# Layer 1 of a decoder trunk: x transposed during the key and value products, freed slots ahead of x's in the weight ring, queries rotated in token order

## The chip, the cores and the metric

The kernel runs on all 8 cores of one Trainium2 chip. Each core works alone on its own 64 prompt tokens (and the tokens ahead of them that it needs) and its own sequence of 4 sample tokens; nothing is exchanged between cores. The metric is the device time in microseconds of the slowest core. Every core reads all weights of both layers itself, as fp32.

## The reference

Two layers; each is one projection, three mixers, one projection back and a residual. Cut to what matters here:

```
h = rmsnorm(x) * norm_pre                      # 2048 features
z = h @ w_in                                   # q | k | v | gate_A | x_B | gate_B | u | v_C | gate_C
q, k = rope(q), rope(k)                        # 16 query heads, 4 key heads, 64 features each
A = windowed attention with a sink per head (window 128; the sample tokens see a cache of 128)
B = (mean over the last 2/4/8/16 positions - x_B) @ pool_w * pool_scale
C = u * (lower-triangular w_s @ layernorm(v_C) + b_s)
y = concat(A * silu(gate_A), B * silu(gate_B), C * silu(gate_C)) @ w_out
x = x + rmsnorm(y) * norm_post
```

## The kernel before

**Weights.** A layer has 56 units (`NB`) of 128 output columns: keys and values `KV0` = 0 to 3, v_C from `VS0` = 4, queries from `Q0` = 8 (8 units), x_B from `XB0` = 16, u from `U0` = 20, the gates from `GB0` = 24, the output projection from `OUT0` = 40. A unit is loaded as two halves of 512 KB, numbered m = 2n + hf in the text (0 to 111 in a layer). SyncE issues all of them on one queue, in this order. Where a half lands is set by a ring: in layer 0 five buffers `w0` to `w4`; in layer 1 also pieces of tensors that are dead by then, by the table `RAW_FIRST` (halves 0 to 61 of layer 1) and then `RAW_TURN` over and over (13 slots). The slots: 0 to 4 `w`, 5 and 6 the first 128 columns of `x`, 7 in `vn`, 8 and 9 in `mix`, 10 to 14 (`RAW_X`) all of `x` as five slots, 15 to 18 `v_tok`, `vsz`, `w_gates`, `w_pool`. Halves 0 to 6 of layer 1 are loaded during layer 0. `load_half` waits until the slot's last half is used; SyncE works in order, so a half that waits holds all later ones.

**Layer 1.** The tokens are few (68, or 132 and 196 with those ahead), so there are two manners. Halves 0 to 15 (keys, values, v_C) are used directly as fp32: 64 products with 196 columns, four banks at once (the key and value stage), then v_C. From n = `Q0` on (96 halves, m = 16 to 111, the grouped stage) the tokens are the stationary side and 512 weight columns the moving side. For that each half is split: ScalarE copies it to `w_hi` (L1039), VectorE makes `w_lo` = w - `w_hi` (L1333); there are five buffers of each (`HS`), so ScalarE can be five halves ahead of TensorE. `group_half` then makes six matmuls of 512 columns per half (L913 to L915, two of each line). Four units make a group of 512 columns in one bank. The result has tokens on the partitions; ScalarE scales it by the token's 1/rms into `zt` (L1210), and `group_turn` transposes it to features on the partitions four times (L739), from where VectorE takes it.

**Queries before.** After that turn VectorE multiplies by cosines (L1384) and in four pieces of 32 partitions by sines (L1387) into `sq`, later adds both into `q_rot` (prompt, L1411) and in four pieces into `q_smp` (sample, L1416). Two groups of queries.

**x.** The residual x lies with features on the partitions. The last step needs it with tokens there: `x_turn` makes 16 transposes in four sets (side banks 0 and 1), at n = `Q0` and `Q0` + 1, and ScalarE copies the four sets into `x_tok` (L1270), which lies in `h`. Only when the fourth set is in its bank may SyncE load weights over `x` (the wait at L694).

**Order.** Every engine has its instructions written out in one loop over n (`m` on ScalarE and VectorE). Small TensorE jobs (`side_plan`) stand at (unit, step); `A0`, `S0`, `UNIT_EVERY` and the others give the unit at which attention, sample scores and so on take place. Layer 1 has four attention units (one per key head), two units of the loop apart.

Of the kernel before, what the change touches and what calls it, by code (L numbers as in the profile page):

```python
# [30 lines left out]
P = 128  # L31
# [45 lines left out]
RAW_TURN = RAW_X + (7, 2, 3, 4, 0, 1, 8, 9)  # L77
# [14 lines left out]
UNIT_EVERY, EXP_AT, DEN_AT, TURN_AT, VALUE_AT, OUT_AT = (1, 2), (0, 1), (0, 2), (1, 3), (2, 5), (2, 6)  # L92
# [84 lines left out]
def side_plan(l):  # L177
# [18 lines left out]
    at(s0, 15, ("ss", 0))  # L196
# [53 lines left out]
def side_bank(l, kind, i):  # L250
    return {"sc": 0, "sd": 1, "vt": i, "xt": i % 2, "ln": 3 - l, "tp": 2, "ss": 2, "spt": 2, "spv": 3, "pm": (i + 1 - l) % 2, "sg": i % 2}.get(kind, 3)
# [13 lines left out]
def program(nc, xt, w_units, cos_t, sin_t, mask_t, smask_t, inv_t, wmask_t, tri_t, ident_t, g_pre_t, g_post_t, g_row,  # L265
            kc, vc, kc_rows, vc_rows, state_t, sink_t, ssink_t, pool_w, pscale_t, ln_g, ln_b, wt_t, wts_t, bs_t,
            y_out, k_out, v_out, pool_out, vn_out, nk_s, nv_s):
    with ExitStack() as ctx:
# [21 lines left out]
        x_tok = h[0:NF[1], :, :].rearrange("p t n -> p (t n)")[:, 0:D]  # L290
# [62 lines left out]
        with ExitStack() as second:  # L353
# [10 lines left out]
        w += [mix_flat[:, KT * NF[1] + i * HK * P:KT * NF[1] + (i + 1) * HK * P].rearrange("p (t c) -> p t c", c=P) for i in range(2)]  # L364
# [18 lines left out]
        w_landed = [sem(f"w_landed{j}") for j in range(RAW4)]  # L383
# [6 lines left out]
        k_swapped, q_swapped = sem("k_swapped"), sem("q_swapped")  # L390
        group_done, zt_ready, h2_hi_ready, h2_ready = sem("group_done"), sem("zt_ready"), sem("h2_hi_ready"), sem("h2_ready")
# [165 lines left out]
        def _(sp):  # L557
# [45 lines left out]
            def load_half(l, n, hf):  # L603
# [41 lines left out]
            for l in range(DEPTH):  # L645

                late = (RAW1 + 1) // 2
                for n in range(NB):
# [41 lines left out]
                    if l == DEPTH - 1 and 2 * n == RAW_FIRST.index(RAW_X[0]):  # L690

                        for q in range(4):
                            b, turn = SIDE[(l, "xt", q)]
                            sp.wait_ge(side_full[b], turn + 1)  # L694
                        used(sp, l, *divmod(max(m for m, v in enumerate(RAW_FIRST) if v in (5, 6)), 2))
# [35 lines left out]
        def _(pe):  # L731
            pe.wait_ge(set_up, 2)
            for l in range(DEPTH):
# [36 lines left out]
                def rms_turn(_):  # L770
# [4 lines left out]
                    return pe.matmul(o[0:nf + XB_LEAD, 1:2], rms[0:1, f - XB_LEAD:NCOL], ident[0:1, 0:1], start=True, stop=True)  # L775
# [19 lines left out]
                def scores(u, e):  # L795
# [3 lines left out]
                    evacuated(pe, l, Q0 + 2 * g + 1)  # L799
# [117 lines left out]

                def group_turn(q):
# [974 lines left out]
```

## Time and profile before

| | us |
|---|---|
| median of 2 runs | 547.76 (546.84 to 548.68) |
| the profiled execution | 547.71 |
| its span on the slowest core (7) | 545.9 |
| spans of cores 0 to 7 | 537.5, 543.0, 534.8, 542.6, 540.4, 545.9, 539.0, 545.9 |
| busy on core 7: TensorE, VectorE, ScalarE | 518.6, 407.3, 364.9 |
| matmuls of layer 1's grouped stage on core 7 | 370.8 to 538.0 |

A page of the profile shows one execution on the slowest core. A matmul's end is modelled, so TensorE counts as busy while it is fed slowly: the rate at which matmuls start says more. "DMA share" is the busy share of the core's 16 DMA engines in a stretch, GB/s what they moved. The granted TensorE clock was 0.992 to 0.998 of full on all cores.

### The profile page before, as it was taken

The numbers are of one execution on the slowest core, as the hardware profiler recorded it, in microseconds if no ns is written. First come the engines' busy times: TensorE is split into PE (matmuls) and PEld (weight loads), VectorE is DVE, ScalarE is ACT, GpSimd is POOL, SyncE is SP. The second block draws the span as 40 slices with busy tenths as digits, with TensorE's granted clock in tenths as the row PEclk, the third lists the DMA queues.
The fourth block names the chain that finished last, engine by engine and source line by source line (L and its number), as shares of the span: only waits on it lengthen the run. The fifth ranks groups of instructions, "written<-read, shape, count | busy, mean of one in ns | idle before, by whom it ended". The sixth has DMA issues, their size and how long they took to land.

```text
span 545.9 us, 9095 instructions; the slowest of 8 cores (534.8 to 545.9 us)
## 1 busy us (share of the span) xinstructions
PE 518.6 (95%) x3270; PEld 440.6 (81%) x3270; DVE 407.3 (75%) x753; ACT 364.9 (67%) x672; POOL 0.9 (0%) x11
## 2 busy tenths in 40 slices
PE   6999999999999999998999999999979799999984
PEld 6999999988888899998999999997545355666542
DVE  1888578967998767877665766656989877698785
ACT  3787588777677765565655554566656878688772
POOL 0000000000000000000000000000000000000000
PEclk9999999999999999999999999999999999999999
DMA  7987899967766799999999881495999999999992
GB/s 178 300 248 180 220 214 262 261 177 188 171 171 157 141 202 235 213 265 259 270 245 293 252 221 57 103 271 182 247 318 332 318 331 339 337 240 292 330 275 50
DMA packets 47028, 127.50 MB, mean 234 GB/s; under 512 B 8632, under 2 KB 16376, under 8 KB 46912
## 3 DMA queue, kind: packets, MB, share of 16 engines
q1 hardware_dynamic: 46752, 126.75, 83.5%
q8 instruction: 26, 0.43, 0.3%
q10 hardware_dynamic: 232, 0.18, 0.2%
q14 instruction: 18, 0.15, 0.1%
HBM read 125.66 MB, written 1.77 MB: 233 GB/s over the span
## 4 chain that ended last, share of the span: by engine, by line
PE 58%; DMA 16%; DVE 13%; ACT 6%; issue 4%; SPq 1%; DVEq 0%; ACTq 0%
PE z L934 16%; PE z L939 10%; DMA w<-in_w_units 8%; DVE w_lo L1333 7%; PE z L931 7%; DMA x<-in_w_units 5%; PE z L913 4%; PE z L915 4%; PE z L914 4%; DMA vn<-in_w_units 4%; ACT w_hi L1039 4%; PE z L937 3%; PE z L938 3%; PE side L739 2%; PE side L744 1%
## 5 line engine op out<-in xcount | busy, mean ns | idle before, releaser
L1333 DVE TENSOR_TENSOR w_lo<-w,w_hi 128x1024 fp32r<-128x1024 f32 (+1 forms) x147 | 178.1, 1219 | 67.9 <-ACT w_hi L1039 66.3
L939 PE MATMUL z<-hs,w_lo 128*128 128x196 f32 (+3 forms) x768 | 200.9, 262 | 0.0
L934 PE MATMUL z<-hs,w_hi 128*128 128x392 f32 (+1 forms) x640 | 196.6, 371 | 0.8 <-DVE w_lo L1333 0.7
L1039 ACT ACTIVATE w_hi<-w 128x1024 fp32r<-128x1024 f32 (+1 forms) x147 | 153.6, 1051 | 46.1 <-DMA w<-in_w_units 20.7
L939 PEld LDWEIGHTS z<-hs,w_lo 128*128 128x128 f32 x768 | 147.1, 192 | 0.0
L934 PEld LDWEIGHTS z<-hs,w_hi 128*128 128x128 f32 x640 | 120.3, 188 | 6.5 <-issue 5.8
L913 PE MATMUL z<-w_hi,h 128*68 128x512 f32 (+1 forms) x128 | 52.3, 408 | 4.9 <-DVE w_lo L1333 4.9
L1333 DVE TENSOR_TENSOR w_lo<-x,w_hi 128x1024 fp32r<-128x1024 f32 x35 | 42.0, 1221 | 11.8 <-ACT w_hi L1039 11.3
L914 PE MATMUL z<-w_lo,h 128*68 128x512 f32 (+1 forms) x128 | 50.3, 393 | 0.0
L915 PE MATMUL z<-w_hi,h 128*68 128x512 f32 (+1 forms) x128 | 50.3, 393 | 0.0
L1039 ACT ACTIVATE w_hi<-x 128x1024 fp32r<-128x1024 f32 x35 | 36.8, 1058 | 17.7 <-DMA x<-in_w_units 11.0
L937 PE MATMUL z<-hs,w_hi 128*128 128x324 f32 (+1 forms) x128 | 39.5, 308 | 4.1 <-DVE w_lo L1331 3.9
L934 PE MATMUL z<-mix_late,w_hi 128*128 128x392 f32 x128 | 38.4, 363 | 1.9 <-DVE mix_late L1339 1.9
L938 PE MATMUL z<-hs,w_hi 128*128 128x324 f32 (+1 forms) x128 | 38.7, 303 | 0.0
L1049 ACT ACTIVATE zl<-z 128x196 f32<-128x196 f32 (+1 forms) x48 | 15.8, 329 | 26.5 <-PE z L939 26.0
L913 PEld LDWEIGHTS z<-w_hi,h 128*68 128x68 f32 (+1 forms) x128 | 17.9, 140 | 17.9 <-DVE w_lo L1333 6.8
L939 PE MATMUL z<-mix_late,w_lo 128*128 128x196 f32 x128 | 32.3, 252 | 0.0
L937 PEld LDWEIGHTS z<-hs,w_hi 128*128 128x128 f32 x128 | 24.7, 193 | 4.7 <-DVE w_lo L1331 4.1
L915 PEld LDWEIGHTS z<-w_hi,h 128*68 128x68 f32 (+1 forms) x128 | 17.9, 140 | 11.7
L913 PE MATMUL z<-w_hi,mix 128*68 128x512 f32 x64 | 25.4, 396 | 1.9 <-DVE w_lo L1333 1.9
L1073 ACT ACTIVATE prob<-prob,sm 128x192 f32<-128x192 f32 x32 | 14.3, 448 | 19.2 <-DVE sm L1523 19.1
L934 PEld LDWEIGHTS z<-mix_late,w_hi 128*128 128x128 f32 x128 | 24.1, 188 | 2.2 <-DVE mix_late L1339 2.2
(220 smaller groups left out, 753.9 us busy)
## 6 DMA issues: line engine op xcount, KB each, us to landing
w<-in_w_units SPq DMA_DIRECT2D x151, 512.0 KB, 7.7
x<-in_w_units SPq DMA_DIRECT2D x39, 512.0 KB, 14.1
mix<-in_w_units SPq DMA_DIRECT2D x16, 512.0 KB, 12.9
vn<-in_w_units SPq DMA_DIRECT2D x9, 512.0 KB, 12.6
x<-in_xt SPq DMA_DIRECT2D x7, 324.0 KB, 10.1
w_gates<-in_w_units SPq DMA_DIRECT2D x4, 512.0 KB, 12.3
w_pool<-in_w_units SPq DMA_DIRECT2D x2, 512.0 KB, 8.9
w<-in_w_units SPq DMA_DIRECT2D x2, 256.0 KB, 8.0
```

The lines of the kernel that those rows point to most:

```text
L913: pe.matmul(o, hi, w_h, start=(k == 0), stop=False)
L914: pe.matmul(o, hi, w_l, start=False, stop=False)
L915: mm = pe.matmul(o, lo, w_h, start=False, stop=(k == KT - 1))
L931: return pe.matmul(out, w[LANDS[(l, n, hf)][0]][:, j, :], rhs(None), start=(i == 0), stop=(i == KT - 1))
L934: pe.matmul(out, hi, rhs(None), start=(i == 0), stop=False)
L937: pe.matmul(out, hi, rhs(0), start=(i == 0), stop=False)
L938: pe.matmul(out, hi, rhs(1), start=False, stop=False)
L939: return pe.matmul(out, lo, rhs(0), start=False, stop=(i == KT - 1))
L1039: act.activation(w_hi[WHERE[(l, n, hf)]][:, c:HK, :], w[slot][:, c:HK, :], ACT.Copy).then_inc(w_hi_ready, 1)
L1049: act.activation(zl[:, n % 2, 0:c], Z[n % NZ][:, c:2 * c], ACT.Copy).then_inc(lo_ready, 1)
L1073: act.activation(prob[:, u % 2, hp, :], prob[:, u % 2, hp, :], ACT.Exp, bias=sm[:, u % 2, 2, hp:hp + 1], scale=SCALE, accum_out=sm[:, u % ...
L1333: dve.tensor_tensor(w_lo[WHERE[at]][:, c:HK, :], w[LANDS[at][0]][:, c:HK, :], w_hi[WHERE[at]][:, c:HK, :].bitcast(F32), ALU.subtract).then ...
```

## The change

Three parts, all in layer 1.

1. **x is turned earlier, and the ring is laid out anew.** `x_turn` stands in the key and value stage, at steps 4, 8, 12 and 15, each set after its own four tiles of x. ScalarE copies three sets before the root of the sum of squares and the fourth behind the copies to `h2`. `x_tok` moves from `h` to the end of `mix`; the two slots in `mix` go, and three slots in `h` (`RAW_H`) come. Slots 5 and 6 are not used again, five halves in x's slots follow at m = 15, and 14 slots turn in `RAW_TURN`.
2. **Queries are rotated in token order.** `rotate_queries` on VectorE multiplies the bank itself (68 tokens x 512) by cosines into `zt` and by sines into `sq` (two pieces), with tables that are turned on TensorE and scaled by 1/rms on ScalarE once; `query_turn` adds both in TensorE's accumulation (8 products with the identity, in the middle of the group, n = 14 and 18); ScalarE copies to `q_rot`, VectorE copies four pieces to `q_smp`. ScalarE's copy to `zt` is gone for these two groups.
3. **Times in the loop.** Attention starts at unit 17 and has three units between (before: 20 and two); sample scores go to bank 3, the values' bank; the layer norm of v_C goes from unit 11 to 27 and 28.

```diff
-RAW1, RAW2, RAW3, RAW4 = 5, 10, 15, 19
-RAW_X = (10, 11, 12, 13, 14)
-RAW_FIRST = (5, 6, 7, 15, 18, 16, 17, 2, 3, 4, 0, 1, 8, 9, 5, 6, 7, 18, 17, 2, 3, 4, 0, 1, 8, 9) + 2 * (RAW_X + (7, 17, 2, 3, 4, 0, 1, 8, 9))
+RAW1, RAW2, RAW3, RAW4, RAW5 = 5, 8, 13, 17, 20
+RAW_X, RAW_H = (8, 9, 10, 11, 12), (17, 18, 19)
+RAW_FIRST = ((5, 6, 7, 13, 16, 14, 15, 2, 3, 4, 0, 1, 7, 16, 15) + RAW_X + (2, 3, 4, 0, 1, 7, 16, 15) + RAW_H + RAW_X + (2, 3, 4, 0, 1)
...
-        for q in range(4):
-            at(Q0 + q // 2, 8 * (q % 2), ("xt", q))
+        for q in range(4):
+            at(KV0, min(4 * q + 4, KT - 1), ("xt", q))
...
                 def x_turn(q):
 
-                    pe.wait_ge(x_ready, (DEPTH - 1) * KT)
+                    pe.wait_ge(x_ready, 4 * q + 4)
...
+                def query_turn(q):
+
+                    n = Q0 + 4 * q
+                    pe.wait_ge(q_parts_ready, q + 1)
+                    evacuated(pe, l, VS0 + 2 + q)
+                    for j in range(4):
+                        for i in range(2):
+                            mm = pe.matmul(turned(n + j), q_parts[i][:, j * P:(j + 1) * P], ident[0:nf, 0:nf], start=(i == 0), stop=(i == 1))
+                        mm.then_inc(z_ready, 1)
...
+                def copy_queries(n):
+
+                    projected(act, l, n)
+                    t = n - Q0
+                    act.activation(q_rot[:, t // 2:t // 2 + 2, 0, :, :], turned_group(n)[:, :, 0:CB].rearrange("p (g e) n -> p g e n", e=2),
+                                   ACT.Copy).then_inc(q_copied, 1)
...
+                def rotate_queries(n):
...
+                    dve.tensor_tensor(a, z, c, ALU.mult)
+                    for i in range(2):
+                        to, of = slice(i * HD // 2, (i + 1) * HD // 2), slice((1 - i) * HD // 2, (2 - i) * HD // 2)
+                        ins = dve.tensor_tensor(b[:, :, to], z[:, :, of], d[:, :, of], ALU.mult)
+                    ins.then_inc(q_parts_ready, 1)
```

**Where instructions stand, before and after.** On SyncE's queue, from half 12 of layer 1 on (before):

```order
L620 DMA mix<-in_w_units 128x1024 [waits x_ready] x2
L620 DMA x<-in_w_units 128x8x128 [waits kv_used] x2
L620 DMA vn<-in_w_units 128x1024 [waits kv_used]
L620 DMA w_pool<-in_w_units 128x1024 [waits kv_used]
L620 DMA w_gates<-in_w_units 128x1024 [waits kv_used]
L620 DMA w<-in_w_units 128x1024 [waits z_ready]
...
L620 DMA mix<-in_w_units 128x1024 [waits half_used]
L620 DMA mix<-in_w_units 128x1024 [waits z_ready]
L620 DMA x<-in_w_units 128x1024 [waits side_full1,side_full0,z_ready]
L620 DMA x<-in_w_units 128x1024 x4
```

The same place in the changed kernel:

```order
L627 DMA vn<-in_w_units 128x1024 [waits kv_used]
L627 DMA w_pool<-in_w_units 128x1024 [waits kv_used]
L627 DMA w_gates<-in_w_units 128x1024 [waits kv_used]
L627 DMA x<-in_w_units 128x1024 [waits side_full1,side_full0,kv_used]
L627 DMA x<-in_w_units 128x1024 x4
L627 DMA w<-in_w_units 128x1024 [waits z_ready]
...
L627 DMA h<-in_w_units 128x1024 [waits z_ready]
L627 DMA h<-in_w_units 128x1024 x2
L627 DMA x<-in_w_units 128x1024 [waits z_ready]
L627 DMA x<-in_w_units 128x1024 [waits w_split] x4
```

The loads over x (behind the wait for `side_full`, x's fourth set) were halves 26 to 30 and are halves 15 to 19; seven halves stood in freed slots ahead of the w buffers, now three do.

On ScalarE, at the end of the key and value stage's norm (before, then changed; `mix<-side` there is the copy to `x_tok`):

```order
L1177 ACTIVATE sq<-x 128x196 [waits x_sum_done]
L1063 ACTIVATE rms<-side,eps 128x196 [waits side_full3]
L1186 ACTIVATE h<-h 128x4x84 [waits h_ready]
L1186 ACTIVATE h<-h 128x4x84 x3
L1193 ACTIVATE vz<-z 128x196 [waits z_ready,out_done]
```

```order
L1214 ACTIVATE sq<-x 128x196 [waits x_sum_done]
L1222 ACTIVATE mix<-side 68x512 [waits side_full0]
L1222 ACTIVATE mix<-side 68x512 [waits side_full1]
L1222 ACTIVATE mix<-side 68x512 [waits side_full0]
L1093 ACTIVATE rms<-side,eps 128x196 [waits side_full3]
L1230 ACTIVATE h<-h 128x4x84 [waits h_ready]
L1230 ACTIVATE h<-h 128x4x84 x3
L1222 ACTIVATE mix<-side 68x512 [waits side_full1]
L1238 ACTIVATE vz<-z 128x196 [waits z_ready,out_done]
```

Three copies moved ahead of the root and one ahead of the first evacuation.

On VectorE, around the first group of queries (before, then changed; `w_lo` rows are splits of halves):

```order
L1333 TENSOR_TENSOR w_lo<-x,w_hi 128x1024 [waits w_hi_ready] x3
L1384 TENSOR_TENSOR sq<-z,cos 128x272 [waits evac_done,z_ready]
L1387 TENSOR_TENSOR sq<-z,sin 32x272 x4
L1333 TENSOR_TENSOR w_lo<-x,w_hi 128x1024 [waits w_hi_ready]
L1333 TENSOR_TENSOR w_lo<-vn,w_hi 128x1024 [waits w_hi_ready]
L1411 TENSOR_TENSOR q_rot<-sq 128x2x128 [waits own_v]
L1416 TENSOR_TENSOR q_smp<-sq 64x2x4 x4
L1333 TENSOR_TENSOR w_lo<-w_gates,w_hi 128x1024 [waits w_hi_ready]
```

```order
L1379 TENSOR_TENSOR w_lo<-h,w_hi 128x1024 [waits w_hi_ready]
L1465 TENSOR_TENSOR zt<-z,cos 68x512 [waits group_done,side_free3]
L1468 TENSOR_TENSOR sq<-z,sin 68x8x32 x2
L1379 TENSOR_TENSOR w_lo<-h,w_hi 128x1024 [waits w_hi_ready] x2
L1379 TENSOR_TENSOR w_lo<-x,w_hi 128x1024 [waits w_hi_ready] x5
L1435 COPY q_smp<-z 64x2x4 [waits q_copied,evac_done,z_ready]
L1435 COPY q_smp<-z 64x2x4 x3
L1379 TENSOR_TENSOR w_lo<-w,w_hi 128x1024 [waits w_hi_ready]
```

Ten instructions of a group became seven, the first three of them ahead of the turn.

## Rows read from the trace of the kernel before

**Rows 1.** Spans and granted clock, two cores.
```profile
core 2: 534.8 us, clock 0.997
core 7: 545.9 us, clock 0.992
```
**Rows 2.** SyncE's queue: waiter, releaser: us, times, longest.
```profile
SPq L694 <- PE side L739: 10.2, 1, 10.2
```
**Rows 3.** SyncE in order of time, core 7: start, us until the last.
```profile
365.25 2.13 SPq L620 DMA_DIRECT2D mix<-in_w_units  x2
377.70 2.37 SPq L620 DMA_DIRECT2D x<-in_w_units  x5
```
**Rows 4.** Stretches, core 7: busy by engine, clock, DMA share, GB/s.
```profile
355.00:373.00 18.00, 18.00 (x156) 17.26 (x155) 10.09 (x26) 11.21 (x25) 0.00 (x0) 1.00 0.93 297
373.00:379.00 6.00, 6.00 (x35) 3.84 (x34) 2.82 (x3) 5.93 (x11) 0.00 (x0) 1.00 0.07 12
...
387.00:425.00 38.00, 31.91 (x144) 18.43 (x143) 33.54 (x57) 25.93 (x33) 0.00 (x0) 1.00 1.01 315
...
470.00:531.00 61.00, 57.93 (x256) 33.91 (x254) 50.70 (x50) 46.81 (x54) 0.00 (x0) 1.00 0.98 282
```
**Rows 5.** Line L915 alone, core 7 then core 2: PE (x), PEld (x2 per half).
```profile
387.20:424.70 37.50, 15.74 (x41) 5.74 (x40) 1.00 1.01 315
424.70:468.50 43.80, 15.70 (x41) 5.51 (x40) 1.00 0.99 328
468.50:510.50 42.00, 23.61 (x61) 8.27 (x60) 1.00 0.99 279
510.50:538.10 27.60, 13.24 (x33) 4.59 (x32) 0.94 0.73 223
...
385.50:419.10 33.60, 15.80 (x41) 5.72 (x40) 1.00 1.02 330
...
504.60:527.00 22.40, 12.82 (x33) 4.40 (x32) 1.00 0.61 197
```
**Rows 6.** Stretches, all engines (PE, PEld, DVE, ACT), core 2 then core 7.
```profile
385.50:419.10 33.60, 31.03 (x143) 18.29 (x141) 32.80 (x57) 24.35 (x32) 0.00 (x0) 1.00 1.02 330
...
387.20:424.70 37.50, 31.41 (x141) 18.10 (x140) 33.08 (x55) 25.63 (x32) 0.00 (x0) 1.00 1.01 315
```
**Rows 7.** ScalarE in order of time, core 7: halves 26 and 30.
```profile
382.04 1.06 ACT L1039 ACTIVATE w_hi<-x 128x1024 fp32r<-128x1024 f32 x1 [0.23 <-DMA x<-in_w_units]
...
389.78 1.06 ACT L1039 ACTIVATE w_hi<-x 128x1024 fp32r<-128x1024 f32 x1 [0.21 <-DMA x<-in_w_units]
```
**Rows 8.** Key and value stage, core 7: TensorE's last halves, ScalarE's root.
```profile
349.32 2.82 PE L931 MATMUL z<-h,w_gates 128*128 128x196 f32 x16
351.98 6.64 PE L931 MATMUL z<-h,w 128*128 128x196 f32 x50
...
349.52 0.42 ACT L1063 ACTIVATE rms<-side,eps 128x196 f32<-128x196 f32 x1 [4.33 <-PE side L752]
```
**Rows 9.** VectorE by line and shape: busy us, mean ns, idle before.
```profile
L1387 DVE TENSOR_TENSOR sq<-z,sin 32x272 f32<-32x272 f32 x8 | 3.5, 437 | 0.2
...
L1416 DVE TENSOR_TENSOR q_smp<-sq 64x8 f32<-64x8 f32 x8 | 1.3, 160 | 0.1
...
L1384 DVE TENSOR_TENSOR sq<-z,cos 128x272 f32<-128x272 f32 x2 | 0.9, 432 | 0.0
L1411 DVE TENSOR_TENSOR q_rot<-sq 128x256 f32<-128x256 f32 x2 | 0.8, 420 | 0.0
L1695 DVE SCALAR_TENSOR_TENSOR vn<-vn,mv,lnp 128x512 f32<-128x512 f32 x1 | 0.8, 752 | 0.1
...
L1744 DVE TENSOR_TENSOR zt<-z,g_tok 68x512 f32<-68x512 f32 x1 | 0.7, 687 | 0.0
```
**Rows 10.** TensorE in order of time, core 7: three small jobs.
```profile
370.46 0.60 PE L739 MATMUL side<-ident,x 128*68 128x128 f32 x4
370.82 0.47 PE L913 MATMUL z<-w_hi,h 128*68 128x512 f32 x1
...
385.64 0.41 PE L739 MATMUL z<-ident,zt 68*128 68x68 f32 x4
```
**Rows 11.** ScalarE by line and shape: the copies to `x_tok`.
```profile
L1270 ACT ACTIVATE h<-side 68x512 f32<-68x512 f32 x4 | 2.1, 580 | 0.0
```

More of the change, by code:

```diff
@@ L713, in _ @@
                             continue
+                        if l == DEPTH - 1 and m == RAW_FIRST.index(RAW_X[0]):
+                            for q in range(4):
+                                b, turn = SIDE[(l, "xt", q)]
+                                sp.wait_ge(side_full[b], turn + 1)
+                            used(sp, l, *divmod(max(m for m, v in enumerate(RAW_FIRST) if v in (5, 6)), 2))
                         c = m + (m > 0)
@@ L774, in rms_turn @@
                     pe.matmul(o[0:nf, 0:1], rms[0:1, f:NCOL], ident[0:1, 0:1], start=True, stop=True)
-                    return pe.matmul(o[0:nf + XB_LEAD, 1:2], rms[0:1, f - XB_LEAD:NCOL], ident[0:1, 0:1], start=True, stop=True)
+                    pe.matmul(o[0:nf + XB_LEAD, 1:2], rms[0:1, f - XB_LEAD:NCOL], ident[0:1, 0:1], start=True, stop=True)
+                    for i, v in enumerate((cos, sin)):
+                        mm = turn(o[0:nf, (i + 1) * HD:(i + 2) * HD], v[0:HD, f:NCOL])
+                    return mm
                 def v_turn(i):
@@ L994, in _ @@
                         group_half(n, 0)
-                        if n % 4 == 0 and 0 < q <= group(OUT0):
+                        if n % 4 == 0 and 2 < q <= group(OUT0):
                             group_turn(q - 1)
+                        if n % 4 == 2 and 0 < q <= 2:
+                            query_turn(q - 1)
                         group_half(n, 1)
@@ L1181, in _, with turn_out @@
                 else:
+                    def turn_out(q):
+                        side.wait_full("xt", q)
+                        side.freed(act.activation(x_tok[:, q * 4 * P:(q + 1) * 4 * P], side.bank("xt", q)[0:nf, :], ACT.Copy), "xt", q)
+                    for q in range(3):
+                        turn_out(q)
                     root("xsum", rms[:, kv0:NCOL], side.bank("xsum", 0)[:, kv0:NCOL])
@@ L1266, in _ @@
                         side.freed(act.activation(mixes[l][:, 8 + g, 0:nf], side.bank("pm", g)[:, 0:nf], ACT.Copy, scale=pscale[:, g:g + 1]), "pm", g)
-                    for q in range(4):
-                        if l == DEPTH - 1 and m == Q0 + q // 2:
-                            side.wait_full("xt", q)
-                            side.freed(act.activation(x_tok[:, q * 4 * P:(q + 1) * 4 * P], side.bank("xt", q)[0:nf, :], ACT.Copy), "xt", q)
                     j = m - TURN_LN[l][0]
@@ L1662, in _ @@
                         split(l, m + LEAD[l], 0)
+                    if l and m in (Q0 + 4, Q0 + 8):
+                        rotate_queries(m - 4)
                     if l == 0 and WIN_AT <= m < WIN_AT + 4:
```

107 lines of the change are left out of this document (59 added, 48 removed).

## The prediction, made before the changed kernel was run

> **What bounds the kernel now.** I read the spans first, then SyncE's waits, then stretches of the busiest part, then the order of time around them. All eight cores do the same work, yet core 2 ends at 534.8 and core 7 at 545.9 us [rows 1]; the metric is core 7's. TensorE's clock is near full on both, so the 11 us come from elsewhere. SyncE's queue has one wait at the line that lets weights over x: 10.2 us, once, until the fourth set of `x_turn` is in its bank [rows 2]. In order of time: halves 24 and 25 are issued from 365.25 to 367.38, then nothing until 377.70, when five halves go over x [rows 3]. What was under way drains: the DMA share falls from 0.93 (297 GB/s) to 0.07 (12 GB/s) between 373 and 379, then stands at 1.01 (315 GB/s) [rows 4]. So core 7's loads are bandwidth-bound on both sides of a hole of about 6 us, and the first half behind the hole reaches ScalarE at 382.04, the fourth after it at 389.78 [rows 7].
>
> Now TensorE's rate, from the windows of the line L915 (two matmuls of six per half, so 40 per 20 halves). Halves 26 to 45 take 37.5 us on core 7 and 33.6 on core 2; halves 46 to 65 take 43.8; 66 to 95 take 42.0, 1.40 per half; the last sixteen 27.6 on core 7 and 22.4 on core 2 [rows 5]. Which engine bounds halves 26 to 45? On core 2 VectorE is busy 32.80 of 33.60 us: it is the bound. On core 7 it has the same work, 33.08, in 37.50 [rows 6]: 4.4 us are waits that core 2 doesn't have, and the loads run at full share there. So core 7 is late by its transfers, core 2 by VectorE.
>
> **Part 1, x earlier and the new ring.** The sixteen transposes cost TensorE 1.5 us in four sets (0.36 from start to start, 370.46 to 370.82 [rows 10]) whether they stand in front of the grouped stage or in the key and value stage: zero net. ScalarE's four copies of 580 ns [rows 11] move too: three go into the 4.33 us that it sits idle before the root [rows 8]; 1.74 us of copies fit there. TensorE's third set waits for ScalarE's first copy to free bank 0; that bank is full at step 4 and asked for again at step 12, 8 x 1.33 us later (below), so the wait is free. The root comes about 1 us later because TensorE itself is pushed back by the sets; the fourth copy and v_C's products stand behind it, and TensorE has some 2.7 us of products left after the root's 349.52 + 0.42 until v_C [rows 8]. If this cover failed the price would be that same 1 us.
>
> The gate. The stage's last half is two steps of eight matmul records; the half ahead of it took 349.32 to 351.98, so a step is 1.33 us; the last step starts at 351.98 + 1.33 = 353.3 and the stage ends at 354.64 [rows 8]. The fourth set is now ahead of the last step, and four sets push all by 4 x 0.36 = 1.4: the bank is full at 355. Call it 355.3 with the semaphore. Of the grouped stage's halves only three stand ahead of the gate, not eleven. Behind it come 15 to 19 over x. The first after the gate took 382.04 - 377.70 = 4.34 us from issue to ScalarE [rows 3, 7]; so half 15 is there at 359.6. From then on the queue need never stop: the x slots, then `w` as v_C's products end. At 297 GB/s a half of 524,288 bytes takes 1.77 us [rows 4], so half 26 lands at 359.6 + 11 x 1.77 = 379.1, against 382.04: 2.9 us earlier. Half 30 then lands at 386.2 against 389.78, and the lead is about 3.6. Why only that, when a hole of 6 us closes? Because before, halves 15 to 19 landed earlier than they will now: the hole moves forward and shrinks. The lead survives only while the halves up to 26 take less than (382.04 - 359.6) / 11 = 2.04 us each, 257 GB/s. That is the point from which this part loses. The nearest rows, 297 and 315, are above it; those of the tail, 282 and 223 [rows 4, 5], lie on both sides, and 223 belongs to a stretch in which the queue runs dry.
>
> In the Trainium skill, "HBM Reference" (the text under its table) says that two NeuronCores share a domain, and that each gets about 358 GB/s with both streaming. An estimate from that figure is 1.46 us a half, half 26 at 375.7, a lead of over 6 us. No stretch here reaches it: 328 and 330 GB/s are the most [rows 5].
>
> What the lead is worth: halves 26 to 45 took 37.5 us on core 7. Fed on time, the next bound is one of the engines. VectorE's 33.08 [rows 6] falls by 2.1 (part 2) and 0.7 (part 3) to 30.3, so it stops being the bound. TensorE: 20 x 1.40 = 28.0 for the halves' matmuls alone and 31.41 by its busy sum with the small jobs [rows 5, 6]; the query turns add 2.4 (part 2), so 30.4 to 33.8. I take 33.0, near the upper end because the small jobs are in the busy sum: **-4.5 us**. The ends are -3.7 and -7.1; if the lead isn't there, 0.
>
> **Part 2, queries in token order.** VectorE, per group before: 0.43 + 4 x 0.44 + 0.42 + 4 x 0.16 = 3.25 us [rows 9]. After: one product of 68 x 512, not in this trace; the nearest row is L1744 of that shape, 0.69. Two more of half that width: between 0.35 and 0.69 each, taken 0.43 by the 272-column rows. Four copies of the `q_smp` kind, 0.64. Sum 2.2, so 1.0 us less per group, **2.1 in both**, already inside the sum above. ScalarE: two copies to `zt` leave, and two of the same bank's size come in their place: zero. TensorE: four transposes of 0.1 us each (0.41 busy for four records at 385.64 [rows 10]) become eight products; each is fp32 with 68 columns. Bounds: 8 x 0.1 = 0.8, and 8 x 0.41 = 3.3 if each took what that row's four take. I take 1.6 (two records for each product), 1.2 more than before per group, 2.4 in both: inside the 33.0. At the dear end it is 5.8 in both, and halves 26 to 45 take 36.4. The turned tables cost TensorE two small turns, at most 0.3 us, on its path: **+0.3**. A new wait comes in: TensorE's products wait for `q_parts_ready`, and `rotate_queries` stands on VectorE in front of the next two splits. Its three operations (1.55 us) delay the next split by as much, against four later operations that no longer stand there (1.8) and up to five split halves ahead of TensorE (5 x 1.40 = 7 us): covered. If the halves are late and the buffers empty, it is 1.5 us per group. Further, ScalarE's copy to `q_rot` stands behind a split of a half, and the first scores wait for it: up to 0.9 us where halves are late.
>
> **Part 3, times.** The layer norm (four operations of 752 ns, 3.0 us [rows 9]) leaves halves 22 to 26, where 0.7 of it falls in the window of halves 26 to 45 on core 7, and goes to 54 to 57. VectorE has room there: halves 46 to 65 take 43.8 us on core 7, against 20 x 1.40 = 28 for the matmuls alone [rows 5]; the rest is attention, pooling and their chains, which leave TensorE waiting on every core. Three units between the heads instead of two spread the same chains over halves 34 to 58, with more products between a score and its use. What that gains is unknown: 0, or at most 10.8 if this window ran like the 33.0 of the one before it. The gain is offset by 3.0 us of norm on VectorE. I take **-1.3**, near the lower end, because the chain per head is unchanged and bank 3 now is shared with the values.
>
> **The rest.** Halves 66 to 95 are at TensorE's rate: **0**. The last sixteen take 27.6 on core 7 and 22.4 on core 2 [rows 5]; that stretch is fed at 223 GB/s and late by loads. Loads that come 4 to 6 us earlier and products that come as much earlier meet as before: **0**. Sum: +0.3 - 4.5 - 1.3 = -5.5. The profiled execution took 547.71 (span 545.9 and 1.8 around it) against a median of 547.76. 545.9 - 5.5 + 1.8 = 542.2; with 0.3 for the spread between cores, since another core may now be last, **542.5 us**.
>
> **Rivals.** *No gain, 546 to 549.* One way is the dear end of the turns (36.4 + 1.5 for the wait: 545.9 - 1.1 + 1.5 + 0.3 + 1.8 = 548.4). The other: loads are a resource that the cores share: if core 7 moves its bytes earlier and its neighbour does too, both get less, and the last half lands when it did. For it: 101% share, and a tail late by loads on core 7 only. Against: the hole of 6 us is idle time, and 6 us at 12 GB/s are lost for good. *Slower, 549 to 553.* The mechanism is the gate in SyncE's in-order queue: seven halves in freed slots stood ahead of the `w` slots, now three do and the x gate holds all else. It decides at 2.04 us per half; at 2.5 half 26 is at 359.6 + 27.5 = 387.1, 5 us late, and halves 16 to 26 wait as well: 547.7 + 1.5 to + 5. For it: SyncE's issues in that stretch wait for v_C's products. Against: 297 GB/s in 355 to 373. *Faster, 534 to 537.* The 4.4 us of waits, VectorE's relief of 2.1, and the tail's lateness (27.6 - 22.4 = 5.2) all go: 545.9 - 4.5 - 2.1 - 5.2 + 1.8 = 535.9. For it: core 2 does it at 534.8 already.
>
> **Chances.** Forecast 0.63, no gain 0.18, slower 0.10, faster 0.09. Range: leaving out the fastest case and most of the slower one gives 538 to 549. About 2% (536.8 and 558.7) is what a measurement of this kernel can tell from no change: faster 0.09, within 0.88, slower 0.03.
>
> **What would show it.** SyncE's wait at the gate for `side_full` gone or under 3 us, and ended about 355; no stretch with a DMA share under 0.5 between 355 and 382; half 26 at ScalarE near 379; halves 26 to 45 near 33 us on core 7; 46 to 65 near 42.5; 66 to 95 at 42.0; and core 7's lead over before still there at the end. The prediction is wrong if half 26 comes after 382, or if the lead at half 66 is gone at the last half: then the loads as a whole set the end, not the hole.

## The result and the profile after

The changed kernel took **552.05 us** (median of 11 runs, 550.02 to 553.13) against 547.46 us (10 runs, 546.09 to 549.59) of the kernel before in the same series: ratio 1.0074 with a 95% interval of 1.0054 to 1.0094. It is slower, by about 4 us (by the ratio), and lies above the upper end of the range (549.0). It stays within the 2% that the prediction named as what a measurement of this kernel can tell from no change; the interval above is narrower and clear of 1. (Some medians further below contain executions in which single cores were disturbed, cores 2 and 3 in the profiled one of parts 1 and 2; the ratios leave such executions out.)

The spans of the profiled execution say first that another core ends last: core 2, which was the fastest with 534.8 us [rows 1]. Core 7, the slowest before, has nearly its old span. The granted clock is lower on both.

```profile
core 2: 549.6 us, clock 0.985
...
core 7: 547.2 us, clock 0.990
```

SyncE's wait at the gate over x, 10.2 us before [rows 2], is now this row (waiter, releaser: us, times, longest):

```profile
SPq L719 <- PE side L746: 1.4, 1, 1.4
```

In the order of SyncE's queue on core 7 (start, us until the last of the row) the three halves in freed slots go out at 343.14 and as below, 5.8 and 6.1 us apart, each behind a step of the key and value stage, and the first over x at 356.87:

```profile
348.89 0.33 SPq L627 DMA_DIRECT2D w_pool<-in_w_units  x1
354.97 0.33 SPq L627 DMA_DIRECT2D w_gates<-in_w_units  x1
356.87 4.63 SPq L627 DMA_DIRECT2D x<-in_w_units  x5
```

Two stretches of core 7 with all engines (PE, PEld, DVE, ACT, POOL, then clock, DMA share, GB/s), first of the changed kernel:

```profile
343.00:357.00 14.00, 14.00 (x90) 13.84 (x89) 7.48 (x20) 6.81 (x19) 0.00 (x0) 1.00 0.27 90
357.00:383.00 26.00, 26.00 (x193) 22.36 (x192) 15.59 (x35) 18.74 (x39) 0.00 (x0) 1.00 0.94 266
```

and of the kernel before:

```profile
343.00:357.00 14.00, 14.00 (x94) 14.00 (x93) 7.62 (x22) 6.67 (x19) 0.00 (x0) 1.00 0.72 165
357.00:383.00 26.00, 26.00 (x188) 21.55 (x187) 16.03 (x29) 19.12 (x35) 0.00 (x0) 1.00 0.72 236
```

The hole at 373 to 379 [rows 4] is gone, and the loads between 343 and 357 fell from 165 to 90 GB/s instead: the hole moved forward.

Now TensorE's rate, by the line of two matmuls of six (L915 before, L928 now), for halves 26 to 45, 46 to 65 and the last sixteen. Core 7 of the changed kernel, then core 2:

```profile
388.60:428.30 39.70, 15.88 (x41) 5.74 (x40) 1.00 1.00 335
428.30:474.30 46.00, 16.34 (x40) 5.79 (x40) 0.93 0.88 273
...
516.20:539.30 23.10, 12.77 (x33) 4.41 (x32) 1.00 0.74 212
...
388.10:431.30 43.20, 16.54 (x41) 6.02 (x40) 0.92 1.01 333
431.30:477.50 46.20, 16.31 (x40) 5.89 (x40) 0.93 0.84 271
```

Against [rows 5]: halves 26 to 45 take 2.2 us more on core 7 and 9.6 more on core 2; 46 to 65 take 2.2 more on core 7; 66 to 95, left out here, take 42 us as before; the last sixteen take 4.5 less on core 7. So the time went into halves 26 to 65. Who is waited for there is in the waits of TensorE on core 7 from 390 to 460 us:

```profile
PE side L746 <- DVE ps L1602: 4.0, 1, 4.0
PE side L834 <- DVE sms L1587: 2.5, 1, 2.5
PE z L746 <- ACT zt L1254: 1.6, 1, 1.6
```

In TensorE's order of time (two places):

```profile
421.95 0.40 PE L928 MATMUL z<-w_hi,h 128*68 128x512 f32 x1
424.80 0.44 PE L834 MATMUL side<-pt,v_tok 128*64 128x128 f32 x4 [2.46 <-DVE sms L1587]
...
434.24 0.40 PE L928 MATMUL z<-w_hi,h 128*68 128x512 f32 x1
438.64 0.66 PE L746 MATMUL side<-ident,ps 128*128 128x128 f32 x2 [4.01 <-DVE ps L1602]
438.95 0.78 PE L926 MATMUL z<-w_hi,h 128*68 128x512 f32 x1
```

The first wait, at half 44, is that of head 0's values: they go into bank 3, and bank 3 now holds the sample scores until VectorE has read them. The second, at half 49, is that of the turn of the sample probabilities. Before the change the same turn waited 0.5 us on core 7:

```profile
PE side L739 <- DVE ps L1550: 0.5, 1, 0.5
```

VectorE isn't short of time in either wait, it does other things first (core 7, order of time):

```profile
420.40 1.23 DVE L1379 TENSOR_TENSOR w_lo<-x,w_hi 128x1024 fp32r<-128x1024 f32 x1
421.54 1.73 DVE L1529 TENSOR_TENSOR ext<-ext 128x396 f32<-128x396 f32 x4
423.31 1.22 DVE L1379 TENSOR_TENSOR w_lo<-x,w_hi 128x1024 fp32r<-128x1024 f32 x1
424.45 0.29 DVE L1587 CUSTOM_DVE_ANT_0 ps<-side,smask 128x132 f32<-128x132 f32 x1
...
434.44 1.23 DVE L1379 TENSOR_TENSOR w_lo<-w,w_hi 128x1024 fp32r<-128x1024 f32 x1 [1.97 <-ACT w_hi L1069]
435.58 0.64 DVE L1541 TENSOR_TENSOR mix<-ext,inv 128x128 f32<-128x128 f32 x4
436.26 0.51 DVE L1544 TENSOR_TENSOR mix<-mix,ext 128x256 f32<-128x256 f32 x2
436.69 1.22 DVE L1379 TENSOR_TENSOR w_lo<-w,w_hi 128x1024 fp32r<-128x1024 f32 x1
437.82 0.15 DVE L1598 TENSOR_TENSOR sms<-sms,ess 128x1 f32<-128x1 f32 x1
```

The read of the sample scores (0.29 us) stands behind two splits and the window sums; the sample probabilities (0.6 us from L1598 to L1602) behind a split, the window means and a second split. These splits are for halves that TensorE needs two to four halves later. The first split ahead of the probabilities was itself late: VectorE sat idle for 1.97 us before it, until ScalarE had made its `w_hi` (the note in brackets at 434.44). The last input of the probabilities was ready from 431.9 on (ScalarE's L1168 starts at 431.73 and takes 0.19). So they stood behind a wait for another engine, and not only behind work.

The third reading is the clock. Core 7 around the second wait (PE, PEld, DVE, ACT, POOL, clock, DMA share, GB/s):

```profile
430.00:434.60 4.60, 4.60 (x25) 2.67 (x22) 2.59 (x4) 4.60 (x13) 0.00 (x0) 1.00 1.00 311
434.60:438.60 4.00, 0.03 (x1) 0.00 (x0) 3.90 (x12) 1.70 (x2) 0.00 (x0) 0.89 1.03 381
438.60:444.80 6.20, 6.16 (x21) 3.23 (x22) 1.90 (x5) 1.40 (x3) 0.00 (x0) 0.52 0.97 344
```

TensorE does 21 instructions in 6.2 us behind the wait, where it did 25 in 4.6 ahead of it: the granted clock stands at 0.5 (1.2 GHz instead of 2.4) for those 6 us. The shorter wait at half 44 didn't do that on cores 0 and 7; on the six others it did, longest on core 2, where the wait was 3.2 us:

```profile
424.00:426.00 2.00, 0.76 (x6) 0.43 (x8) 1.97 (x6) 0.00 (x0) 0.00 (x0) 0.55 1.01 365
426.00:428.00 2.00, 2.00 (x8) 1.08 (x9) 0.58 (x1) 0.00 (x0) 0.00 (x0) 0.50 1.06 322
```

Halves 36 to 45 take 26.9 us on core 2 and 23.4 on core 7; that is what makes core 2 the slowest in this execution. Hence **theory A**: the loss is two handovers from VectorE to TensorE that the third part made late, each with the lower clock behind it. Rivals: **B**, the ring (too few halves ahead of the gate); **C**, the new query path; **D**, TensorE would wait for splits anyway, and the handovers only show it.

### The profile page after: what moved, and what is told of

The parts are those of the page before. It is cut to its first block and busy times, and to the rows that moved or that the text cites. A ratio compares the mean times of both kernels' runs of the same rounds, so it can differ in the third digit from the quotient of the medians.

```text
span 549.6 us, 9141 instructions; the slowest of 8 cores (542.9 to 549.6 us)
## 1 busy us (share of the span) xinstructions
PE 524.9 (96%) x3296; PEld 447.4 (81%) x3296; DVE 405.0 (74%) x747; ACT 364.1 (66%) x674; POOL 0.9 (0%) x11
## 3 DMA queue, kind: packets, MB, share of 16 engines
HBM read 125.66 MB, written 1.77 MB: 232 GB/s over the span
## 5 line engine op out<-in xcount | busy, mean ns | idle before, releaser
L926 PE MATMUL z<-w_hi,h 128*68 128x512 f32 (+1 forms) x128 | 53.5, 418 | 0.6 <-DVE w_lo L1379 0.6
L927 PE MATMUL z<-w_lo,h 128*68 128x512 f32 (+1 forms) x128 | 51.8, 405 | 0.0
L928 PE MATMUL z<-w_hi,h 128*68 128x512 f32 (+1 forms) x128 | 51.7, 404 | 0.0
L1379 DVE TENSOR_TENSOR w_lo<-x,w_hi 128x1024 fp32r<-128x1024 f32 x34 | 41.1, 1221 | 10.3 <-ACT w_hi L1069 9.8
L1069 ACT ACTIVATE w_hi<-x 128x1024 fp32r<-128x1024 f32 x34 | 35.7, 1059 | 16.2 <-PE z L928 8.6
L928 PEld LDWEIGHTS z<-w_hi,h 128*68 128x68 f32 (+1 forms) x128 | 18.5, 145 | 12.4 <-issue 1.4
L926 PEld LDWEIGHTS z<-w_hi,h 128*68 128x68 f32 (+1 forms) x128 | 18.5, 144 | 12.5 <-issue 3.3
L1103 ACT ACTIVATE prob<-prob,sm 128x192 f32<-128x192 f32 x32 | 14.3, 448 | 19.0 <-DVE sm L1575 18.9
L927 PEld LDWEIGHTS z<-w_lo,h 128*68 128x68 f32 (+1 forms) x128 | 18.6, 145 | 9.6 <-issue 0.8
L928 PE MATMUL z<-w_hi,mix 128*68 128x512 f32 x64 | 25.2, 394 | 0.0
```

The costliest lines, as they stand in the source:

```text
L926: pe.matmul(o, hi, w_h, start=(k == 0), stop=False)
L927: pe.matmul(o, hi, w_l, start=False, stop=False)
L928: mm = pe.matmul(o, lo, w_h, start=False, stop=(k == KT - 1))
L1069: act.activation(w_hi[WHERE[(l, n, hf)]][:, c:HK, :], w[slot][:, c:HK, :], ACT.Copy).then_inc(w_hi_ready, 1)
L1103: act.activation(prob[:, u % 2, hp, :], prob[:, u % 2, hp, :], ACT.Exp, bias=sm[:, u % 2, 2, hp:hp + 1], scale=SCALE, accum_out=sm[:, u % ...
L1379: dve.tensor_tensor(w_lo[WHERE[at]][:, c:HK, :], w[LANDS[at][0]][:, c:HK, :], w_hi[WHERE[at]][:, c:HK, :].bitcast(F32), ALU.subtract).then ...
```

## The experiments

In the table are the durations of four stretches, worked out from the starts of the halves' first matmuls in each profiled execution: the least and the most over the cores, in us. The ratio is to the kernel before on the same chip. The row of parts 1 and 2 has cores 4 to 7. The runs were taken on several chips, on which the median of the kernel before was 547.5 to 548.8 us, so times are compared by the ratios.

| kernel | median us | ratio (95%) | 26-35 | 36-45 | 46-55 | last 16 |
|---|---|---|---|---|---|---|
| before | 547.46 | 1 | 16.9-18.7 | 16.5-18.9 | 23.3-24.2 | 22.2-27.5 |
| changed | 552.05 | 1.0074 (1.0054-1.0094) | 16.3-17.0 | 22.7-26.9 | 24.2-25.7 | 22.2-23.1 |
| changed, again | 551.87 | 1.0068 (1.0043-1.0093) | 16.3-16.6 | 22.6-26.2 | 24.2-25.7 | 22.2-22.3 |
| part 1 alone | 544.84 | 0.9938 (0.9909-0.9967) | 16.8-17.4 | 16.5-17.6 | 23.2-23.9 | 22.2-22.4 |
| part 2 alone | 554.63 | 1.0100 (1.0067-1.0133) | 16.4-17.7 | 22.9-25.8 | 22.3-22.4 | 22.2-24.2 |
| part 3 alone | 562.1 | 1.0144 (1.0068-1.0219) | 15.7-20.6 | 23.3-25.0 | 24.3-25.5 | 22.2-25.1 |
| parts 1 and 2 | 549.03 | 1.0020 (0.9986-1.0055) | 16.8-17.1 | 20.3-23.9 | 22.3-22.4 | 22.2-23.8 |
| changed, read first | 547.30 | 0.9976 (0.9947-1.0006) | 16.3-17.3 | 18.8-21.0 | 24.2-25.6 | 22.2-23.4 |
| changed, probabilities first | 545.97 | 0.9954 (0.9919-0.9988) | 16.3-16.6 | 22.7-25.0 | 18.6-18.7 | 22.2-23.9 |
| changed, both first | 543.02 | 0.9889 (0.9852-0.9925) | 16.3-17.6 | 18.8-20.7 | 18.6-18.7 | 22.2-24.5 |
| changed, wait filled | 550.14 | 1.0009 (0.9983-1.0034) | 16.3 | 22.6-24.8 | 22.8 | 22.2-25.3 |
| both first, old ring | 544.39 | 0.9939 (0.9918-0.9960) | 16.3-20.5 | 18.9-23.1 | 18.6-18.7 | 22.2-25.1 |
| both first, old queries | 542.67 | 0.9899 (0.9869-0.9929) | 14.9-18.3 | 19.0-19.6 | 18.6-18.7 | 22.2-22.7 |
| both first, norm early | 542.30 | 0.9884 (0.9848-0.9920) | 17.5-20.4 | 18.8-20.4 | 18.6-18.7 | 22.2-23.7 |

### Each part alone

**Part 1 alone**, on the kernel before (with the waits and the slots in `mix` and `h` that go with it, and the four `x_turn` sets in the key and value stage):

```diff
-RAW_X = (10, 11, 12, 13, 14)
+RAW_X, RAW_H = (8, 9, 10, 11, 12), (17, 18, 19)
...
-            at(Q0 + q // 2, 8 * (q % 2), ("xt", q))
+            at(KV0, min(4 * q + 4, KT - 1), ("xt", q))
```

> Part 1 alone (x turned in the key and value stage, new ring); queries and times in the loop as before. Theory A (the loss comes from the times): the two long waits of TensorE at halves 44 and 49 (2.5 to 3.3 and 4.2 us on the changed kernel) are not here, halves 36 to 45 take 17 to 18 us as before and not 22.7 to 26.9, halves 26 to 45 take 33 to 34 us on all cores, the last sixteen halves 22.2 to 23: 543 to 546 us. Theory B (the loss comes from the ring, since only three halves instead of seven stand ahead of x's gate): halves come later and the time is that of the changed kernel, 550 us or more.

Measured 544.84 us, ratio 0.9938: faster, as theory A has it. B falls: the ring gains 0.6%. Only a part of the gain is where the prediction put it: halves 26 to 45 take 33.9 to 34.4 us on all cores, near what core 2 took with VectorE busy all the time [rows 6], and 34.2 on core 7 instead of 37.4. The other part is in the last sixteen (22.4 at most; 27.5 on core 7 before), where the prediction had nothing. What disappears is the lateness of single cores.

**Part 2 alone**:

```diff
-                            own.mark(dve.tensor_tensor(turned_q[1][a:a + 32], z[b:b + 32], ...
+                        dve.wait_ge(q_copied, t // 4 + 1)
...
+                    if l and m in (Q0 + QCOPY, Q0 + 4 + QCOPY):
+                        copy_queries(m - QCOPY)
```

> Part 2 alone (queries rotated in token order); ring and times as before. Theory A: VectorE has 2 us less in halves 26 to 45, TensorE 2.5 us more of its own; where TensorE waited for splits that cancels: 546 to 548.5 us, same as before. Theory C (the loss comes from the query turn and the waits around it): 550 us or more, with waits of TensorE at the turns of the first groups.

Measured 554.63 us, ratio 1.0100, against theory A's "same". Halves 36 to 45 take 22.9 to 25.8 us. It has one long wait, at half 39. On core 4 (its slowest), by the waits of TensorE (the profile names no releaser for it, "issue"):

```profile
PE side L842 <- issue: 6.0, 1, 6.0
```

L842 are the sample scores, at unit 19. They need `q_smp`, which VectorE copies at its own unit 19, behind ScalarE's `copy_queries`, and both behind splits of halves that are not there yet (VectorE, core 4, order of time; TensorE starts the scores at 418.17, as the copies end):

```profile
416.24 1.23 DVE L1373 TENSOR_TENSOR w_lo<-x,w_hi 128x1024 fp32r<-128x1024 f32 x1 [1.10 <-ACT w_hi L1067]
417.38 0.69 DVE L1429 COPY q_smp<-z 64x8 f32<-64x8 f32 x4
```

The same kind of handover, then, made by part 2. The changed kernel doesn't have this wait; part 3 puts the sample scores at unit 20, which gives the copy more time. C is right for this part alone, though the wait isn't at the query turns where C expected it, and not for the changed kernel, whose waits are two others. So what the parts cost doesn't add: +1.0% and +1.4% for parts 2 and 3 alone, -0.6% for part 1, and +0.7% for all three.

**Part 3 alone**:

```diff
-UNIT_EVERY, EXP_AT, ... = (1, 2), ...
+UNIT_EVERY, EXP_AT, ... = (1, 3), ...
...
-"tp": 2, "ss": 2, "spt": 2
+"tp": 2, "ss": 2 + l, "spt": 2
```

> Part 3 alone (attention from unit 17 and three units apart, sample scores in bank 3, layer norm late). Theory A: both long waits of TensorE are here (values of head 0 for bank 3, about 2.5 us; sample probabilities, about 4 us), with the granted clock at the lower level behind them: 4 to 8 us over the kernel before, 551 to 556 us. Theories B and C: no such loss, 545 to 548 us.

Measured 562.1 us as a median of six, and a ratio of 1.0144, which rests on three executions (554.79, 554.85 and 558.64 us) and has the widest interval here: slower, but by how much is uncertain. Both waits are there without parts 1 and 2. Core 1, the slowest, has these rows:

```profile
PE side L739 <- DVE ps L1550: 4.0, 1, 4.0
...
PE side L821 <- DVE sms L1535: 2.8, 1, 2.8
```

**Parts 1 and 2**, the times as before:

> Parts 1 and 2, times as before. Theory A: what the prediction had for these two parts without the third, halves 26 to 45 near 33 us, 46 to 65 as before (43.8), the last sixteen 22.2 to 23: 541.5 to 544.5 us. Theories B and C: 550 us or more.

Measured 549.03 us, ratio 1.0020: neither. The wait for the sample scores of part 2 alone is in it too (4.5 us on core 4, 2.4 on core 1), which the expectation had left out.

### The two handovers

One operation of VectorE is moved (**read first**):

```diff
+                    if l and m == S0[l] + l:
+                        sample_read()
                     if l and m == SUMS_AT[0]:
                         window_sums()
```

> The changed kernel with one operation of VectorE moved: the read of the sample scores (0.29 us) stands ahead of the window sums and of a split, not behind them, so that bank 3 is free before head 0's values need it. Theory A (the waits for VectorE's place in its order are the loss): the 2.5 to 3.3 us wait at half 44 goes and with it the lower clock behind it, 2.5 to 6 us less in halves 36 to 45 (22.7 to 26.9 before, 19 to 20.5 expected), 546 to 549 us. Theory D (TensorE only waits there for what it would wait for anyway a little later, since splits are behind): halves 36 to 55 take the same in sum, 48 to 52 us, and the time stays at 550 to 553.

547.30 us, ratio 0.9976. Halves 36 to 45 fall to 18.8 on three cores, 3.9 us less than the 22.7 of the changed kernel's best cores, where the wait itself was 2.3 us. The other 1.6 fit the lower clock that those cores had behind it; no run parts them for this wait. Halves 46 to 55 keep their 24 to 25.6 us.

The three operations for the sample probabilities ahead of the first split of their unit (**probabilities first**):

```diff
+                    if l and m == SPROB_AT[l]:
+                        sample_probs()
                     if l:
                         split(l, m + LEAD[l], 0)
```

> The changed kernel with VectorE's three operations for the sample probabilities (0.6 us) ahead of the split at m = 24, not behind two splits and the window means. Theory A: the 4.0 to 4.2 us wait at half 49 goes, halves 46 to 55 take 20 to 21 us instead of 24.2 to 25.7, time 547 to 549 us. Theory D: the same time goes into waits for splits behind it, 550 to 553 us.

545.97 us, ratio 0.9954. Halves 46 to 55 take 18.6 or 18.7 us on every core instead of 24.2 to 25.7. That is a larger gain than was expected (20 to 21 us).

**Both first**:

> Both moves. Theory A: no wait of TensorE over 1.8 us in halves 36 to 55, no stretch at the lower clock, halves 26 to 45 near 35 us and 46 to 65 near 41, the last sixteen 22 to 24: 541.5 to 545 us, faster than the kernel before. Theory D: 549 us or more.

**543.02 us**, ratio 0.9889 (0.9852 to 0.9925): faster than the kernel before by 1.1%, than the changed one by 1.8% (0.9889 / 1.0074). Theory D falls: the waits did not come back as waits for splits. Its slowest core, 1, shows only these waits from 390 to 460 us:

```profile
PE z L746 <- ACT zt L1254: 1.3, 1, 1.3
...
PE side L834 <- DVE sms L1587: 0.3, 1, 0.3
```

and in VectorE's order the probabilities now stand in front of the split, 0.6 us in all, with time enough:

```profile
433.12 1.22 DVE L1379 TENSOR_TENSOR w_lo<-w,w_hi 128x1024 fp32r<-128x1024 f32 x1
434.26 0.15 DVE L1598 TENSOR_TENSOR sms<-sms,ess 128x1 f32<-128x1 f32 x1
...
435.00 1.23 DVE L1379 TENSOR_TENSOR w_lo<-w,w_hi 128x1024 fp32r<-128x1024 f32 x1
```

### The clock by itself

To part the wait from the clock behind it, the wait was kept and filled with 16 products of ones that nobody reads (**wait filled**):

```diff
                     o = side.bank("spt", 0)
+                    for _ in range(16 * l):
+                        pe.matmul(o[:, 0:P], ones[:, :], ones[:, 0:P], start=True, stop=True)
                     pe.wait_ge(sprob_ready, l + 1)
```

> The changed kernel with 16 products of ones (about 0.23 us each, 3.7 us) in the sample's turn, ahead of TensorE's wait for the sample probabilities at half 49, into the bank that this job owns; the wait's end is not changed by them. If the loss is the wait plus the lower clock behind it: the granted clock stays at 1.00 from 434 to 446 us and halves 46 to 55 take 1.5 to 3 us less (22.5 to 24), time 548.5 to 551 us. If the lower clock costs nothing since TensorE is not the limit there: halves 46 to 55 stay at 24.2 to 25.7 us.

550.14 us, ratio 1.0009 against 1.0074, the intervals apart: faster with more work. TensorE's order on core 7, and its two stretches, during and behind the wait:

```profile
433.13 0.40 PE L930 MATMUL z<-w_hi,h 128*68 128x512 f32 x1
433.36 3.73 PE L851 MATMUL side<-ones 128*128 128x128 f32 x32
437.44 0.44 PE L746 MATMUL side<-ident,ps 128*128 128x128 f32 x2 [0.34 <-DVE ps L1604]
```

```profile
432.50:438.50 6.00, 5.66 (x42) 4.60 (x40) 5.04 (x15) 2.68 (x3) 0.00 (x0) 1.00 0.96 348
438.50:445.00 6.50, 6.50 (x37) 3.76 (x36) 4.05 (x10) 4.47 (x9) 0.00 (x0) 1.00 0.99 251
```

The turn of the sample probabilities (437.44) starts 4.31 us after the last product of the halves (433.13), about as long as in the changed kernel (4.40), but the granted clock stays at 1.00, and TensorE does 37 instructions in 6.5 us. Halves 46 to 55 take 22.8 us on all cores instead of up to 25.7. So of the 6.8 us that the move of the probabilities brings on core 7 (25.5 - 18.7), about 4.1 are the wait and 2.7 (25.5 - 22.8) the clock. On cores 4 and 5 of the changed kernel the clock came back sooner, and these halves took 24.2 us there, only 1.4 over the 22.8.

### What the parts are worth once the handovers are right

**Old ring** (parts 2 and 3, both operations first, x turned and the ring as before):

> Parts 2 and 3 with both of VectorE's operations moved ahead, but the ring and the turn of x as before. Theory A (the ring gives an even supply of halves and takes the waits out of the last sixteen): the hole of 6 us in the loads is back, halves 26 to 35 take 17 to 18.5 us on cores whose loads are late (16.3 with the new ring), the last sixteen 24 to 27 on two or more cores; 546 to 549 us, 0.6 to 1.0% slower than with all three parts and both moves. Theory E (the ring is worth nothing once the times are right): 541.5 to 544.5 us.

544.39 us, ratio 0.9939 against 0.9889. SyncE's wait at the gate is back (core 6, the slowest), and behind it the half-empty stretch:

```profile
SPq L699 <- PE side L744: 10.2, 1, 10.2
```

```profile
367.00:373.00 6.00, 6.00 (x55) 5.77 (x54) 5.08 (x12) 5.74 (x12) 0.00 (x0) 1.00 1.00 272
373.00:381.00 8.00, 8.00 (x54) 5.97 (x53) 4.00 (x7) 4.28 (x8) 0.00 (x0) 1.00 0.50 200
```

Halves 26 to 35 take 20.5 us on that core, and the last sixteen 25.1 on core 3. This is less of a loss than was expected: 544.39 us lies in the range given for a ring that is worth nothing (541.5 to 544.5), only one core took over 24 us in the last sixteen, and the two intervals of the ratios (0.9918 to 0.9960 and 0.9852 to 0.9925) overlap a little. Part 1 alone (0.9938) shows a gain of about 0.6%; here it is 0.5%, in the same direction and near the edge of what these runs can tell.

**Old queries** (parts 1 and 3, both operations first):

> Parts 1 and 3 with both of VectorE's operations moved ahead, queries rotated as before. If the rotation in token order pays here (VectorE's 2 us less in halves 26 to 45 against TensorE's 2.6 us more): 26 to 45 take longer than the 35.1 us of the version with all three parts, 543 to 546. If it costs what TensorE has more and VectorE is not the bound any more with the layer norm gone from there: halves 26 to 45 take 32.5 to 34 us and the time is 540 to 542 us.

542.67 us, ratio 0.9899: no different from 0.9889. The rotation in token order is worth nothing in time that these runs can tell. Neither branch of the expectation was met. Halves 26 to 45 take 34.3 us on three cores, less than the 35.1 with all three parts, since TensorE has no query turns of 1.7 us; on the five others they take 35.1 to 37.7, with waits for ScalarE's `zt` and for splits (2.8 and 2.7 us on core 4, against 0.5 and none with all parts). In the time the two come out even.

This run against part 1 alone (0.9899 and 0.9938) is also the worth of part 3 with its two operations in the right place: 0.4%, the intervals overlapping.

**Norm early** (all parts, both first, `LN_AT` back to (11, 11)):

> All three parts and both moves, the layer norm of v_C back at unit 11. Prediction's term (3.0 us of VectorE leave halves 22 to 26 and what follows): if VectorE is the bound there, halves 16 to 35 take 2 to 3 us more than 14.8 + 16.3, 544 to 546 us; if not, no change, 541.5 to 544 us.

542.30 us, ratio 0.9884. Halves 26 to 35 take 17.5 us and more, where they took 16.3 on most cores, with a wait of 2.4 us for a split on the slowest core. The move of the norm gains 1.2 us there; that is 0.2% of the time, less than these intervals can tell, and the ratio is the same.

The changed kernel itself was measured again on one of the chips:

> The changed kernel itself, as the measure for the others on this chip: 550 to 553 us, 0.5 to 1.0% over the kernel before.

551.87 us, ratio 1.0068, as expected.

## Why the prediction was wrong, step by step

- **The step that failed** is part 3: "I take -1.3 ... because the chain per head is unchanged and bank 3 now is shared with the values". The sharing was named and not priced, and no wait for it or for the sample probabilities was in the sum. Halves 36 to 55 cost 48.9 us on core 7 (23.4 + 25.5) against 42.4 before (18.9 + 23.5), and 38.6 (19.9 + 18.7) with the two operations of VectorE moved. The question that wasn't asked is which VectorE instruction frees the bank, and what stands ahead of it: two splits and the sums. The same holds for the sample probabilities, which moved from unit 23 to 24 on VectorE while their reader stayed at unit 25: its wait was 0.5 us before and 4.0 after. Both can be read from the order of instructions.
- **The price of a wait.** Every wait was priced at its length. The two handovers cost some 10 us of the kernel's time (1.0074 against 0.9889). On core 7 they are 10.3 us of halves 36 to 55 (48.9 - 38.6): 6.5 are the waits themselves and about 2.7 the lower clock behind the second.
- **Halves 26 to 45** were forecast at 33.0 us and measured 39.7 on core 7. Without the waits the best cores reach 35.1 (16.3 + 18.8), 2.1 above the forecast, with 0.5 us of waits in TensorE from 390 to 460 us: TensorE's own work is the bound there, and it was put too low. Attention now starts three units earlier, which may be what it has more; no run parts it.
- **Halves 46 to 65**: forecast 42.5, measured 46.0 on core 7, and 39.2 to 40.4 without the waits (39.9 on core 7). Here the third part pays more than 1.3 us; only the handovers took it back.
- **The gate.** Its wait under 3 us (measured 1.4) and the hole's going were right, and it opened as forecast (22.4 us after the start of the key and value stage on core 7, 22.3 by the prediction). The size wasn't: half 15 took 6.4 us from issue to landing, not 4.3, the eleven halves behind it 1.88 us each, not 1.77, and half 26 landed at 383.9 on core 7, not at 379.1, past the 382 that the prediction named as a sign of being wrong. Counted from the start of the key and value stage on the same core it's 49.4 us, 49.0 before: no lead, though the halves kept well under the 2.04 us at which the prediction had the lead end; the first transfer took it. On core 1 it's 46.1 against 49.1. Short stretches did move more than the 330 GB/s that the prediction had as the most (381 GB/s in the 4.0 us of the second wait). (Of the grouped stage's halves, m = 16 and up, none stands ahead of the gate now and ten did before; the prediction's "three" and "eleven" are a miscount that no sum uses.)
- **The last sixteen halves** were put at 0, as "late by loads" and shifting along. They took 23.1 instead of 27.6 us on core 7. Here the faster rival's term (5.2 us) was nearly the right one, and part 1 alone has it too (22.4 us on core 7).
- **The costs of the operations** held. The products of the cosines took 684 ns (0.69 forecast), those of the sines 409 (0.43), the copies 162 (0.16):

```profile
L1468 DVE TENSOR_TENSOR sq<-z,sin 68x256 f32<-68x256 f32 x4 | 1.5, 409 | 0.0
L1465 DVE TENSOR_TENSOR zt<-z,cos 68x512 f32<-68x512 f32 x2 | 1.4, 684 | 0.0
L1435 DVE COPY q_smp<-z 64x8 f32<-64x8 f32 x8 | 1.3, 162 | 0.1
```

  A query turn took 1.7 us (1.6 forecast). The sets of x cost TensorE 0.44 us each in the key and value stage, 0.36 before; what that stage got longer by (1.6 us on all cores, 0.3 of it with part 2 alone, as forecast for the turned tables) halves 16 to 25 got shorter by (14.8 instead of 16.4).
- **The rivals.** "Slower" had the sign and the wrong mechanism: the halves behind the gate came at 1.88 us, and halves 26 to 35 took 16.3 us on core 7, not more than before. "No gain" named the waits of VectorE only through the query turns.
- The forecast of 542.5 us is, within 0.5, what the kernel gives once the two operations stand elsewhere (543.02). That doesn't save it: it is luck, since errors of opposite sign are in it. On core 7 of that kernel halves 26 to 45 take 36.3 us (33.0 forecast), 46 to 65 take 39.9 (42.5), and the last sixteen 22.3 (27.6).

## What to carry to other kernels

When a bank or a buffer gets a second user, find the instruction that frees it, on the other engine, and list what stands ahead of it in that engine's order; a 0.3 us read behind two splits and some sums cost about 5 us here (1.0074 against 0.9976). Short operations for which another engine waits belong ahead of long ones whose reader is several steps away. When one of several linked times in a schedule is moved, move or check each partner, and measure parts alone as well as together, since one part can hide another's wait. An operation that is ready can also stand behind a wait for another engine, as the probabilities did for 1.97 us.

## What the runs showed of the hardware

A wait of TensorE cost more than its length. Behind the wait of 4.0 us its granted clock stood at 0.5 (1.2 GHz) for about 6 us on core 7, though the engine was busy again, and that cost 2.7 us more; with products of ones in the wait it stayed at 1.00. Behind the first wait two cores kept 1.00 (0 and 7, waits of 2.5 us) and six fell (waits of 2.3 us on cores 1, 3, 5 and 6, 2.4 on core 4, 3.2 on core 2), so the length alone doesn't decide it. On core 7 the clock was back at the full level while TensorE worked on:

```profile
446.00:448.00 2.00, 2.00 (x11) 1.30 (x10) 1.86 (x7) 1.10 (x2) 0.00 (x0) 1.00 0.74 283
```

The Trainium skill, "TensorE: Matmul & The Clock Gate" (Part 1), says that the array's clock is passed at half rate after idling and at the full rate after sustained work. The rows above agree with both halves of it: 0.5 behind the wait, 1.00 again from 446 us.

The first transfer behind a stretch of 90 GB/s took 6.4 us from issue to landing, where the prediction had taken 4.3 from another stretch; why it took longer was not tested.

Unexplained is how far the start of the key and value stage varies: 331 to 338 us over cores and executions of all these kernels, though layer 0 is the same in them. A difference of this size decides which core ends last.
